# States between chunks moved to VectorE from step 88, and three gate products moved to the second half

**Trace summary.** How to read it: one execution, slowest core, us unless ns; L and a number is a source line. 1 busy time by engine, 2 the same in 40 slices (tenths; PEclk the granted TensorE clock), 3 DMA queues, 4 the chain that set the end, 5 groups by cost and what they waited for, 6 DMA issues and landing times.

```text
span 827.6 us, 18489 instructions; the slowest of 8 cores (811.6 to 827.6 us)
## 1 busy us (share of the span) xinstructions
PE 702.8 (85%) x5707; PEld 403.0 (49%) x5785; DVE 506.2 (61%) x885; ACT 411.7 (50%) x838; POOL 479.1 (58%) x935
## 2 busy tenths in 40 slices
PE   1546899899897998899879878599998998998986
PEld 1433556445555655555545556257443443443432
DVE  2589769896899689768947534831833333342442
ACT  4588664776678478767844646315421120220220
POOL 0099999996999999999999999800000000000000
PEclk9999999999999999999969999957999999999999
DMA  5957537416374359588922742427500502304204
GB/s 154 251 171 165 52 37 118 167 59 86 50 104 91 37 82 140 118 128 95 162 105 86 116 142 83 151 78 234 200 1 29 175 0 77 128 0 118 87 1 152
DMA packets 108663, 87.45 MB, mean 106 GB/s; under 512 B 78336, under 2 KB 93016, under 8 KB 106712
## 3 DMA queue, kind: packets, MB, share of 16 engines
q1 hardware_dynamic: 80088, 65.27, 28.8%
q0 software_dynamic: 25504, 16.52, 15.8%
q10 hardware_dynamic: 2976, 4.49, 1.6%
HBM read 83.66 MB, written 33.54 MB: 142 GB/s over the span
## 4 chain that ended last, share of the span: by engine, by line
PE 42%; issue 27%; POOL 17%; DVE 6%; DMA 4%; ACT 2%; SPq 0%; ACTq 0%; DVEq 0%; POOLq 0%
PE ps L312 42%; POOL PRD L510 8%; POOL SUM L510 2%; POOL SX L510 2%; DVE xnb L1318 2%; POOL NEWR L510 1%; POOL SUE L510 1%; DMA xin<-x 1%; DMA ldt<-ssm_log_dt 1%; POOL PRE L510 1%; POOL wa_d L500 1%; DVE ps L1312 1%; DMA out<-xres 1%; DMA xres<-x 1%; DVE nst L1325 0%
## 5 line engine op out<-in xcount | busy, mean ns | idle before, releaser
L312 PE MATMUL ps<-WA,xnT 128*128 128x512 bf16 (+1 forms) x987 | 148.4, 301 | 26.5 <-DVE qbf L1312 17.9
L312 PEld LDWEIGHTS ps<-WA,xnT 128*128 128x128 bf16 x1024 | 77.0, 99 | 90.5 <-issue 40.6
L312 PE MATMUL ps<-xnT,wg 128*128 128x512 bf16 x502 | 115.1, 379 | 0.5
L1305 ACT ACTIVATE sga<-ps,bias 128x512 f32<-128x512 f32 x32 | 22.0, 687 | 135.8 <-PE ps L312 135.7
L312 PEld LDWEIGHTS ps<-xnT,wg 128*128 128x128 bf16 x512 | 49.9, 98 | 60.7 <-issue 0.4
L1245 ACT ACTIVATE PT<-ps 128x1024 bf16<-128x1024 f32 (+2 forms) x64 | 61.2, 956 | 36.6 <-PE ps L312 36.5
L1312 DVE TENSOR_TENSOR PT<-PT,s_band 128x1024 bf16<-128x1024 bf16 (+2 forms) x64 | 52.7, 824 | 35.6 <-ACT PT L1245 35.4
L510 POOL TENSOR_TENSOR SX<-SUE,PRE 128x64 bf16<-128x64 f32 x127 | 66.6, 525 | 0.3 <-POOL NEWR L510 0.2
L312 PE MATMUL ps<-QKT 64*128 64x128 bf16 (+3 forms) x624 | 49.8, 287 | 19.8 <-ACT PT L1245 16.0
L312 PE MATMUL ps<-wo,mixT 128*128 128x512 bf16 x252 | 55.7, 379 | 10.9 <-DVE mixT L1312 10.7
L510 POOL TENSOR_TENSOR PRE<-M,NEWR 128x128 f32<-128x128 f32 x127 | 64.6, 509 | 0.0
(11 more groups left out here) (191 smaller groups left out, 1494.0 us busy)
## 6 DMA issues: line engine op xcount, KB each, us to landing
xin<-x SPq DMA_DIRECT2D x16, 512.0 KB, 6.7
xres<-x SPq DMA_DIRECT2D x16, 512.0 KB, 4.4
out<-xres SPq DMA_DIRECT2D x16, 512.0 KB, 5.1
VA<-vtok SPq DMA_DIRECT2D x64, 64.0 KB, 4.7
wg_d<-w_in POOLq DMA_DIRECT2D x4, 1024.0 KB, 10.9
za_d<-zas ACTq DMA_DIRECT2D x16, 256.0 KB, 2.2
zal<-za_d SPq DMA_DIRECT2D x16, 256.0 KB, 3.1
wg<-wg_d SPq DMA_DIRECT2D x4, 1024.0 KB, 13.5
```

The costliest lines, as they stand in the source:

```text
L312: return T.matmul(out, lhsT, rhs, start=start, stop=stop, skip_group_check=True)
L1305: A.activation(out=M.sga[n % 2][:], in_=pt[:], func=AF.Sigmoid, bias=M.bgate[:, k:k + 1]).then_inc(S(kind), 1)
```

**Starting point.**

| | before |
|---|---|
| median of 3 runs (lowest, highest) | 832.94 us (829.74, 867.84) |
| profiled execution, its time | 828.99 us |
| its span, slowest core (all cores) | 827.6 us (811.6 to 827.6) |
| mean granted TensorE clock, per core | 0.955 to 0.972 |
| busy: PE, DVE, ACT, POOL | 702.8, 506.2, 411.7, 479.1 us |
| share of the chain that ended last: PE, issue, POOL | 42%, 27%, 17% |
| scan, one operation, mean: PRD, SUM, NEWR (pair) | 496, 459, 368 ns |
| scan, one operation, mean: PRE, SUE, SX (between) | 509, 450, 525 ns |
| GpSimd's last instruction of the scan ends | 535.75 us |

**Computes.**

```python
h = rms_norm(x, norm_w)
u_a, z_a, q, k, v, z_b, g = split(h @ w_in)
# attention: 8 slots x 3 patterns (window, dilation), q and k normalised and rotated
attn = softmax-weighted sum of the three patterns' outputs
y_b = (attn * silu(z_b)) @ w_proj_attn
# state space, forward and backward over 2048 tokens, 32 groups, 64 complex states
x_t = (er * exp(i * li * dt)) * x_{t-1} + B u_t      # associative scan
y_s = gelu(Re(C_f x_f) + Re(C_b x_b) + D * u)
val, gate = split(y_s @ w_glu + b_glu)
y_a = (val * sigmoid(gate) * silu(z_a)) @ w_proj_ssm
mix = sigmoid(g_a) * y_a + sigmoid(g_b) * y_b
x = x + mix @ w_out
```

**Modification.** From step 88 on GpSimd scans the pairs alone, into a ring of 16 states. VectorE takes them four at a time in the last head pair: it casts the odd states into SX and forms the even ones. The DMA issues of the later head pairs' weights and of z_a's weights, which stood ahead of and in the scan, stand between the output factors ahead of it; the remaining ones come at earlier steps. Of the four gate products, the first stays at the first half's first gelu tile, the others go to tiles 9 to 11, in the second half; the queue loads z_a's tiles 2 to 8, then the projection's weights, and then the later gates. Two semaphores are merged into others.

```diff
+KD = 88
-    M.NEWR = sb("NEWR", SCAN + 1536, [128, 8, 32, 2], F32)
+    M.NEWR = sb("NEWR", SCAN + 1536, [128, 16, 32, 2], F32)
+    M.EVP = sb("EVP", VA0 + 16384, [128, 4, 32, 2, 2], F32)
+    M.EVS = sb("EVS", TMP + 6656, [128, 4, 32, 2], F32)
...
             elif n == 10:
-                Y.wait_ge(S("conv"), 16)
+                Y.wait_ge(S("late_x"), 10)
...
             Y.dma_start(out=M.szr[:], in_=szb_d[v]).then_inc(S("d_szr"), 16)
-        Y.dma_start(out=M.wps[:], in_=wps_d).then_inc(S("d_wps"), 16)
-        for n in range(2, 16):
+            if v == 0:
+                for n in range(2, 9):
+                    load_za(n)
+                Y.wait_ge(S("late_x"), 10)
+                Y.dma_start(out=M.wps[:], in_=wps_d).then_inc(S("d_wps"), 16)
+        for n in range(9, 16):
             load_za(n)
...
         for n in range(16 - NCA):
+            if n:
+                store_WA(2 + (n > 5), (n - 1) % 5) if n < 11 else w_in_cols(wza_d, 512, 512, "c_wa3")
...
-        for blk in range(3):
-            store_WA(2, blk)
...
         for k in range(128):
-            if k in (3, 8):
-                store_WA(2, 3 + k // 8)
-            if k == 13:
-                w_in_cols(wza_d, 512, 512, "c_wa3")
-            if k in (17, 21, 25, 29, 33):
-                store_WA(3, (k - 17) // 4)
...
             gt(prd[:], M.M16[:], both, ALU.mult).then_inc(S("scan_p"), 1)
-            if k:
+            if even:                                  # even = 0 < k <= KD
                 gt(pre[:], M.M8[:], both, ALU.mult).then_inc(S("even_p"), 1)
-            if i == 0 and b:
+            if i == 0 and b and k <= KD:
                 odd_states(b - 1)
...
+            elif k >= KD + 16 and k % 4 == 0:
+                G.wait_ge(S("late_x"), (k - KD - 16) // 4 + 1)
             gt(new, tot[:], prd[:, :, :, 1], ALU.add).then_inc(S("scan_x"), 1)
-            if k:
+            if even:
                 G.wait_ge(S("even_t"), k)
                 gt(between, toe[:], pre[:, :, :, 1], ALU.add).then_inc(S("even_x"), 1)
...
                 if kind == "yf" and gb == 0:
-                    T.wait_ge(S("conv"), 12 if blk == 0 else 16)
-                    T.wait_ge(S("even_x"), 95 if blk == 0 else 127)
+                    T.wait_ge(S("conv"), KD // 8)
+                    T.wait_ge(S("even_x"), KD)
+                    T.wait_ge(S("late_x"), 2 if blk == 0 else 10)
...
+        def late_states(j):
+            k = KD + 4 * j
+            V.wait_ge(S("scan_x"), k + 4)
+            st = M.NEWR[:, k % 16:k % 16 + 4]
+            n = 4 if j < 9 else 3
+            V.tensor_copy(out=M.SX[:, :, :, 3 + 2 * k:10 + 2 * k:2], in_=st.rearrange("p s g r -> p g r s"))
...
+            tt(M.EVP[:, 0:n], M.M8[:].unsqueeze(1).broadcast_to([128, n, 32, 2, 2]),
+               st[:, 0:n].unsqueeze(3).broadcast_to([128, n, 32, 2, 2]), ALU.mult).then_inc(S("late_p"), 1)
+            V.wait_ge(S("late_p"), 2 * j + 1)
+            tt(M.EVS[:, 0:n], M.EVP[:, 0:n, :, :, 0], M.EVP[:, 0:n, :, :, 1], ALU.add).then_inc(S("late_p"), 1)
+            V.wait_ge(S("late_p"), 2 * j + 2)
+            between = M.SX[:, :, :, 4 + 2 * k:4 + 2 * k + 2 * n - 1:2]
+            tt(between, between, M.EVS[:, 0:n].rearrange("p s g r -> p g r s"), ALU.add).then_inc(S("late_x"), 1)
...
+                if hp == 3 and t >= 4 and (t % 2 == 0 or t == 21):
+                    late_states(t // 2 - 2 if t < 21 else 9)
...
-            elif kind == "gelu" and n < 4:
-                V.wait_ge(S("d_szr"), 16 * (n + 1))
-                tt(M.HB[n][:], M.HB[n][:], M.szr[:], ALU.mult).then_inc(S("hbz"), 1)
+            elif kind == "gelu" and n in (0, 9, 10, 11):
+                v = n - 8 if n else 0
+                V.wait_ge(S("d_szr"), 16 * (v + 1))
+                tt(M.HB[v][:], M.HB[v][:], M.szr[:], ALU.mult).then_inc(S("hbz"), 1)
```

More of the change, by code:

```diff
@@ L278, in build @@
     M.CT = sb("CT", SCAN + 4608, [128, 2, 32, 16], F32)
-    M.BBk = sb("BBk", SCAN + 5120, [128, 2, 32, 16], BF16)
+    M.BBk = sb("BBk", SCAN + 5632, [128, 2, 32, 16], BF16)
     M.Kall = [sb("Kall%d" % i, VA0 + 1920 * i, [16, 4, 15, 16], BF16) for i in range(8)]
@@ L384, in sync_program @@
                 Y.dma_start(out=M.wrow[blk:blk + 1, 64 * half:64 * half + 64], in_=dr[nm].unsqueeze(0)).then_inc(S("d_wqk"), 16)
-        Y.dma_start(out=M.ropeb[:], in_=dr["c_rope"]).then_inc(S("d_rope"), 16)
+        Y.dma_start(out=M.ropeb[:], in_=dr["c_rope"]).then_inc(S("d_wqk"), 16)
         for i in range(9, 16):
@@ L641, in odd_states @@
             G.tensor_copy(out=M.SX[:, :, :, 3 + 16 * b:18 + 16 * b:2],
-                          in_=M.NEWR[:].rearrange("p s g r -> p g r s")).then_inc(S("conv"), 1)
+                          in_=M.NEWR[:, 0:8].rearrange("p s g r -> p g r s")).then_inc(S("conv"), 1)
         prev = M.zst[:]
         for k in range(128):
-            if k in (3, 8):
-                store_WA(2, 3 + k // 8)
-            if k == 13:
-                w_in_cols(wza_d, 512, 512, "c_wa3")
-            if k in (17, 21, 25, 29, 33):
-                store_WA(3, (k - 17) // 4)
-            if k == 37:
+            if k == 10:
                 rows(wglu_d, "w_glu", "c_late")
-            if k == 42:
+            if k == 18:
                 rows(wps_d, "w_proj_ssm", "c_late")
-            if k == 47:
+            if k == 26:
                 rows(wpa_d, "w_proj_attn", "c_late")
-            if k in (52, 57, 62, 67):
-                i = (k - 52) // 5
+            if k in (34, 42, 50, 58):
+                i = (k - 34) // 8
                 w_in_cols(wg_d[i], (4096, 5120, 4608, 5632)[i], 512, "c_late")
-            if k == 72:
+            if k == 66:
                 rows(wo_d, "w_out", "c_late")
             b, i = divmod(k, 8)
-            prd, tot, new = M.PRD[k % 2], M.SUM[k % 2], M.NEWR[:, i]
-            pre, toe, between = M.PRE[k % 2], M.SUE[k % 2], M.SX[:, :, :, 2 + 2 * k]
+            prd, tot, new = M.PRD[k % 2], M.SUM[k % 2], M.NEWR[:, i if k < KD else k % 16]
+            even = 0 < k <= KD
+            if even:
+                p = (k + k // KD) % 2
+                pre, toe, between = M.PRE[p], M.SUE[p], M.SX[:, :, :, 2 + 2 * k]
             both = prev.unsqueeze(2).broadcast_to([128, 32, 2, 2])
@@ L669, in gpsimd_program @@
             gt(prd[:], M.M16[:], both, ALU.mult).then_inc(S("scan_p"), 1)
-            if k:
+            if even:
+                if k == KD:
+                    G.wait_ge(S("even_x"), KD - 1)
                 gt(pre[:], M.M8[:], both, ALU.mult).then_inc(S("even_p"), 1)
-            if i == 0 and b:
+            if i == 0 and b and k <= KD:
                 odd_states(b - 1)
@@ L679, in gpsimd_program @@
             G.wait_ge(S("scan_t"), k + 1)
-            if i == 0 and b:
+            if i == 0 and b and k < KD:
                 G.wait_ge(S("conv"), b)
+            if k == KD + 1:
+                G.wait_ge(S("even_x"), KD)
+            elif k == KD + 8:
+                G.wait_ge(S("conv"), KD // 8)
+            elif k >= KD + 16 and k % 4 == 0:
+                G.wait_ge(S("late_x"), (k - KD - 16) // 4 + 1)
             gt(new, tot[:], prd[:, :, :, 1], ALU.add).then_inc(S("scan_x"), 1)
-            if k:
+            if even:
                 G.wait_ge(S("even_t"), k)
@@ L687, in gpsimd_program @@
         G.wait_ge(S("scan_x"), 128)
-        odd_states(15)
         G.wait_ge(S("c_late"), 128)
@@ L773, in tensor_program @@
                 if i == LAG:
-                    T.wait_ge(S("lri"), 1)
-                    T.wait_ge(S("dt"), 1)
+                    T.wait_ge(S("lri"), 2)
                     T.wait_ge(S("bias"), 1)
                     T.wait_ge(S("braw"), 2)
-                    T.wait_ge(S("d_wqk"), 96)
+                    T.wait_ge(S("d_wqk"), 112)
                     T.transpose(ps[3][:, 0:2], M.wrow[:], identf[0:2, 0:2]).then_inc(S("w_tr"), 1)
@@ L1285, in scalar_program @@
                 A.wait_ge(S("glu_mm"), 2 * n + 2)
+                if n == 1:
+                    A.wait_ge(S("late_x"), 10)
                 if n >= 2:
@@ L1353, in norm_weights @@
         def norm_weights():
-            V.wait_ge(S("d_rope"), 16)
-            V.wait_ge(S("d_wqk"), 96)
+            V.wait_ge(S("d_wqk"), 112)
             for k in range(2):
@@ L1370, in vector_program @@
         V.tensor_copy(out=M.LRI[:], in_=ps[0][:, 0:64].rearrange("p (a g) -> p a g", a=2)).then_inc(S("lri"), 1)
-        V.tensor_copy(out=M.DT[:], in_=ps[0][:, 64:96]).then_inc(S("dt"), 1)
+        V.tensor_copy(out=M.DT[:], in_=ps[0][:, 64:96]).then_inc(S("lri"), 1)
         V.wait_ge(S("lri"), 1)
         V.tensor_scalar(out=M.LRI[:, 0, :], in0=M.LRI[:, 0, :], scalar1=-1e-4, scalar2=None, op0=ALU.min).then_inc(S("lri"), 1)
-        V.wait_ge(S("lri"), 2)
+        V.wait_ge(S("lri"), 3)
         tt(M.ZZ[:, 2, :], M.LRI[:, 0, :], M.LRI[:, 0, :], ALU.mult).then_inc(S("zm"), 1)
@@ L1380, in vector_program @@
         V.reciprocal(out=M.ZZ[:, 2, :], in_=M.ZZ[:, 2, :]).then_inc(S("zm"), 1)
```

(10 more changed lines are left out.)

**Outcome.** The kernel now needs 0.88% more time.

Over 20 runs of each, the changed kernel takes 835.59 us at the median (831.82 to 842.47), the kernel before 829.84 us. Some executions take some per cent longer, with the cores of one die or both at a lower clock; ratios and means over executions leave these out, medians don't. The ratio is 1.0088, 95% interval 1.0070 to 1.0107: a little slower, where 17 us less had been forecast. The profiled execution took 842.47 us, the longest of the 20; its slowest core is core 7, with a span of 841.4 us (all cores 816.2 to 841.4).

The account below looks back on a forecast made before the run. TensorE was taken to do most of the last 330 us, held up by two waits and then by the lower clock. 3.9 + 5 + 15 - 7 = 17 us less gave 817 us, range 803 to 834.

Parts of the forecast that it names:

- Even with dependent operations bare, the scan should end before the attention does: GpSimd's scan: losing 39 steps of three operations, 1.48 us each, about 58 us, ends TensorE's 3.9 us wait.
- the price of the late groups: VectorE in the last head pair: ten groups of four operations, 2.1 us a group, 21 us in all.
- 5 us reach TensorE, 2 of them at the end of the attention: VectorE's gaps take most of the late groups' 21 us; 5 us delay TensorE, 2 at the attention's end.
- The waits that were to go: TensorE's waits for VectorE's sgt products, 5.5 us, mostly go; 3.9 us for GpSimd's last cast of scan states go.
- The clock mostly holds: With the pause before the second half filled, TensorE mostly keeps full clock, gaining 15 us; otherwise only some 2 us gained.
- The 15: Gain counted from the clock holding, out of 17.1 us of full speed lost from 530 to 580 us.
- nearly always busy: TensorE from 530 to 580 us, at the lower clock of 1.2 GHz, losing 17.1 us of full speed.
- The estimate for the three later gate products: Second half: the three gate products moved there, one load apart, may cost 2 us.

**Why the prediction was wrong.**

It forecast 17 us less (817 us, 803 to 834); the kernel takes 835.6 us at the median against 829.8, by the ratio 0.9% more.

**Main cause.** VectorE's last two groups of states (steps 120 to 127) stand in its program ahead of the copies of the attention's last results and of the first state outputs, and VectorE works in order. The copies come late, TensorE stands behind them, and its clock falls to 1.2 GHz: the first half's state output grows from 18.2 to 26.1 us over the mean of the cores. With only these two groups moved behind the first state outputs the kernel takes 828.2 us, 0.9987 (0.9951 to 1.0022) of the kernel before, instead of 1.0088, and that stage 19.9 us. Two things make the copies late: the groups' work, and scan steps that GpSimd finishes, on six of the eight cores, only after TensorE has begun that stage. VectorE waits up to 8.0 us for these steps, 2.3 over the mean, but not at all on two cores, the slowest among them. With the same operations left in place but without this wait the kernel takes 832.1 us, 1.0032 (0.9999 to 1.0064), and the stage 23.6 us. So the wait and the work each have a part; how large each is, the runs do not settle.

**Two steps failed.** The first is "Even with dependent operations bare, the scan should end before the attention does". It priced the 39 steps at the three operations taken away, 1.48 us each and 58 us in all. But the two halves of a step had filled each other's pauses: an undisturbed step went from 2.01 to 1.56 us, and over the mean of steps 88 to 127 from 2.59 to 1.96. The scan ended 27 us sooner, not 58, at 505.5 us, while the first state output begins at 501.9.

**The second is the price of the late groups.** The size of a group was near: 2.1 us had been estimated, and on the trace its four operations take 0.42 + 0.68 + 0.42 + 0.70 = 2.2 us. But of their load "5 us reach TensorE, 2 of them at the end of the attention" was the count; head pair 3 grew by 1.2 us, and the state output behind it by 7.9, of which 3.8 are idle time, while the lower clock took 6.4 us of full speed there and none before. What stands behind the last groups in VectorE's program, that VectorE could wait for the scan there, and the clock behind such a pause were not thought of.

**The waits that were to go did go.** TensorE's wait for sgt, VectorE's product in the linear unit, fell from 5.4 to 0.1 us over the mean in the first linear unit, and the wait for the scan's end from 2.7 to 0; that stage shrank from 23.7 to 14.1 us. But 1.4 us of waiting for sgt came up in the second linear unit, where there had been none.

**"The clock mostly holds" was right for the second half and over-sized.** Its state output lost 9.7 us of full speed before and none after, but shrank by 6.7 us, not 15. The 15 were read from the slowest core, whose state output lost 16.3 us; three of the eight cores had no long stretch at the lower level there. TensorE was not "nearly always busy" in all of the window that was read either: from 530 to 540 us it worked 5.88 us. And the clock fell in the first half instead (0.0 to 6.4 us).

**Not priced at all:** the moved DMA issues start the scan 7.8 us later (201.0 against 193.2 us). GpSimd has made that up by step 88 (427.4 us, before 428.1). The delay is no cause of the loss by itself: with the issues back at their old places the changed kernel is as slow (1.0092, 1.0058 to 1.0126). In its trace TensorE reaches the first state output 6.5 us earlier (495.4 against 501.9 us) and the scan ends only 1.0 us earlier, so VectorE waits 8.7 us for it instead of 2.3, and the stage takes 31.3 us. And the kernel before with only the issues moved gives 0.9957 (0.9914 to 1.0001), as the time comes back in the head pairs (2.3 us) and where TensorE had waited for the scan's end (2.0). Also not priced: the projection weight wpa is loaded behind the later gates, and TensorE waits 1.7 us for it where the mixing begins. The estimate for the three later gate products, 2 us, is close to the second linear unit's growth of 2.3 us, but with the gate products alone moved that stage grew by 0.6; so the agreement may be luck.

**The parts alone.** With only the states moved to VectorE the ratio is 1.0081 (1.0044 to 1.0117): the wait for the scan's end is gone, TensorE still waits 3.1 us for sgt, and the first state output takes 30.8 us. With only the gate products and their loads moved it is 1.0071 (1.0041 to 1.0100): TensorE waits 5.3 us for the scan's end instead of 2.7, and 2.7 us for wpa.

**What stays open** is why the kernel is only level once the two groups stand later. The mean of its eight cores' spans is then 816.4 us against 819.8, 3.4 us shorter, but the slowest core, which the metric takes, is only 0.8 us shorter. The trace of that kernel still shows the first exp 4.7 us later (199.4 against 194.7 us), 244.1 us from the mixing on against 241.1, of which 2.0 us are the wait for wpa, and two cores on which the clock is low in the first state output. None of these was tried by itself.

**What to carry to other kernels.**

Where two chains interleave on one engine, taking one away doesn't save the sum of the removed durations: the pauses that it had filled open again. The pitch before is read between two starts of the same operation; the pitch after is the remaining operations plus their pauses (here 2.01 and 1.56 us, where 1.48 us had been counted as saved). Work handed from a slow engine to one that works in order belongs behind everything that it isn't needed for: ask not only how long it takes, but when its input is ready and what stands behind it. And what a wait in front of a stage at the lower clock is worth is not to be read from one core: here the slowest core lost 16.3 us of full speed, the mean 9.7, and the stage gave back 6.7. It is gained only as long as no new pause opens at another stage, and a gain of the cores' mean need not reach the slowest core (3.4 and 0.8 us with the two groups moved).

**What the runs showed of the hardware.**

DMA issues between GpSimd's products can lengthen VectorE's products beside them: with issues between GpSimd's factors, on core 3 three products of VectorE's own factors (128x576, two operands from SBUF) took 3.08 to 3.29 us where the same ones had taken 1.58 to 1.79, and the last of them ended at 147.1 us instead of 142.0 over the mean of the cores. Each of the three lay beside two GpSimd products that followed an issue directly. With only the issues moved two such products took 3.10 and 3.08 us.

GpSimd and VectorE slow each other in operations of two SBUF operands: on core 2 of the changed kernel, where the two overlapped, GpSimd's PRD product took 0.63 us instead of 0.43, and VectorE's EVP product 0.93 instead of 0.68. The Trainium skill, "SBUF — State Buffer", section "SBUF: two separate sides", has such instructions take a port pair that the two engines share for their whole length, the other engine blocked; the trace agrees in that both are longer where they overlap, but that one waits out the other's whole instruction these numbers don't show.

On core 2 of the changed kernel the clock that had fallen near the start of the state output didn't come back while its products ran: it stayed at 0.50 from 505 to 520 us, with TensorE busy 8.7 of the last 10 us of it, and was at 1.00 from 525 us on, after the gelu tiles, which began at 517 us.
